# Expert blocks reach their rows through a slot table of row numbers, in place of a padded table of copied rows

### What does this kernel compute?

```python
def moe_ffn(h, w_group, b_group, w_router, b_router, w_gate, w_up, w_down):
    """Hierarchical MoE: top-1 expert group, then top-2 SwiGLU experts within that group."""
    ...
    eid = (g_top * EXPERTS_PER_GROUP + e_top).reshape(-1).astype(jnp.int32)
    w_f = wts.reshape(-1)
    order = jnp.argsort(eid)
    ...
    xs = x_pad[slot_tok].reshape(n_blocks, MOE_BLOCK, d)

    def expert_block(args):
        xb, e = args
        hid = jax.nn.silu(xb @ w_gate[e]) * (xb @ w_up[e])
        return hid @ w_down[e]

    ys = lax.map(expert_block, (xs, blk_expert)).reshape(n_slots, d)
    out = jnp.zeros((n + 1, d), ys.dtype).at[slot_tok].add(ys * slot_w[:, None].astype(ys.dtype))
    return out[:n].reshape(shp)

def trunk_layer(...):
    ...
    x = x + mod_x[2] * mixer_output(fx, ox, zx, onorm_g, w_out)
    x = x + mod_x[5] * moe_ffn(modulate(rmsnorm_2(x, norm2_g), mod_x[3], mod_x[4]),
                               w_group, b_group, w_router, b_router, w_gate, w_up, w_down)
    ...

def reference(...):
    x = first_block(...)      # state-space mixer, convolution, squared-ReLU MLP
    return second_block(...)  # trunk_layer (Fourier and gated delta mixers, then moe_ffn), final norm
```

### Which lines change?

The token rows are stored once, in their order, in a DRAM table of 512 rows. A table of one float32 for each slot is filled early with a number out of range, and after routing eight indirect DMAs scatter the 1024 numbers `512 * r + token` (r: first or second choice) into it. One indirect DMA then fetches the slots of all blocks (38 rows of 64 numbers) to SBUF. TensorE transposes them into PSUM, and VectorE makes of them the row numbers for each block, in pieces of half or quarter rows. Each block now fetches token rows with one indirect DMA, and writes its outputs with another, straight to row `512 * r + token` of an output table of 1024 rows; indices beyond the bound are skipped. The closing gather becomes eight plain DMAs of 128 successive rows. The output table alone is zeroed (4 MB; before, 12 pieces of 6144 KB), and rows of the last four experts stay zero in it. Five small constant tables and the step that made gather indices fall away, four small tables are new. The seven blocks of 16 slots now have 32, the number of possible overflow blocks goes from 21 to 19, and no block loads more rows than it has tokens. TensorE waits for the row numbers before its second down projection.

```diff
...
-NOV = 21
+NOV = 19
 FIXED = 3
 LATE = 4
 RANK_BLOCKS = [1] * FIXED + [3, 2, 2, 2, 2] + [1] * (NE - FIXED - 5)
-RANK_ROWS = [CAP] * 14 + [32] * 7 + [16] * 7 + [32] * LATE
-CAP_STEPS = ((2.5, 128.0), (3.5, -64.0), (7.5, -64.0), (13.5, -32.0), (20.5, -16.0), (27.5, 16.0))
+RANK_ROWS = [CAP] * 14 + [32] * (NE - 14)
+CAP_STEPS = ((2.5, 128.0), (3.5, -64.0), (7.5, -64.0), (13.5, -32.0))
...
-ROWS_IN = [16 * sum(PARTS[m] for m in range(FIXED, n + 1) if m % 4 == n % 4) for n in range(NBLK)]
-ROWS_OUT = [16 * sum(PARTS[m] for m in range(n + 1) if m % 2 == n % 2) for n in range(NL)]
+ROWS_IN = [16 * ((n - FIXED) // 4 + 1) for n in range(NBLK)]
+ROWS_OUT = [16 * (n // 2 + 1) for n in range(NL)]
...
-ZPIECES = 12
-ZROWS = XROWS // ZPIECES
+NOWHERE = 1048576.0
...
-        xs = nc.dram_tensor("expert_rows", [XROWS, D], F32, kind="Internal").ap()
+        token_rows = nc.dram_tensor("token_rows", [T, D], F32, kind="Internal").ap()
+        expert_out = nc.dram_tensor("expert_out", [2 * T, D], F32, kind="Internal").ap()
+        slot_table = nc.dram_tensor("slot_table", [XROWS], F32, kind="Internal").ap()
+        table_init = at(184, 1)[:, 0:XROWS // P]
+        block_slots = at(176, 1)[0:NBLK, 0:CAP]
+        slots_f = at(192, 1)[:, 0:2 * NBLK]
+        slots_x = at(172, 1)[:, 0:4 * NBLK]
+        block_index = at(192, 1)[:, 2 * NBLK:6 * NBLK].bitcast(I32)
+        ov_slot = at(192, 1)[:, 6 * NBLK:6 * NBLK + 1]
+        ov_f = at(192, 1)[:, 6 * NBLK + 1:6 * NBLK + 3]
+        ov_index = at(192, 1)[:, 6 * NBLK + 3:6 * NBLK + 5].bitcast(I32)
+        block_at = at(192, 1)[:, 6 * NBLK + 5:6 * NBLK + 6]
+        block_row = at(192, 1)[:, 6 * NBLK + 6:6 * NBLK + 7].bitcast(I32)
...
-        def zero_rows(sp, j):
-            if j == 0:
-                sp.wait_ge(sem("zero_ready"), 1)
-            dst = xs[ZROWS * j:ZROWS * (j + 1)].rearrange("(p r) (u c) -> p (r u) c", p=P, u=2)
-            sp.dma_start(dst, zero[:].unsqueeze(1).to_broadcast([P, 2 * ZROWS // P, 512])).then_inc(sem("xs_zeroed"), 16)
+        def zero_out(sp):
+            sp.wait_ge(sem("zero_ready"), 1)
+            dst = expert_out.rearrange("(p r) (u c) -> p (r u) c", p=P, u=2)
+            sp.dma_start(dst, zero[:].unsqueeze(1).to_broadcast([P, 4 * T // P, 512])).then_inc(sem("rows_stored"), 16)
...
+            for k in range(KT):
+                sp.wait_ge(sem("xm_ready"), k + 1)
+                sp.dma_start(token_rows[P * k:P * k + P], xm[k]).then_inc(sem("rows_stored"), 16)
             released(0)
             load(8, 2)
...
         def pool_experts(pool):
-            pool.wait_ge(sem("xs_zeroed"), 16 * ZPIECES)
+            pool.wait_ge(sem("slots"), 16)
+            pool.wait_ge(sem("rows_stored"), 16)
             pool.wait_ge(sem("routed"), ROUTED["idx"])
+            table = slot_table.rearrange("(s o) -> s o", o=1)
             for k in range(KT):
-                pool.wait_ge(sem("xm_ready"), k + 1)
                 for r in range(2):
-                    pool.indirect_dma_start(xs, bass.IndirectOffsetOnAxis(ap=idx[:, r, k:k + 1], axis=0), xm[k], None).then_inc(
-                        sem("scattered"), 16)
-            pool.wait_ge(sem("scattered"), 16 * 2 * KT)
-            pool.wait_ge(sem("routed"), ROUTED["order"])
-
-            def rows_of(t, row, n, h, parts=2):
-                r = t[row:row + n] if isinstance(row, int) else t[bass.ds(row, n)]
-                return r[:, D // parts * h:D // parts * (h + 1)]
-
-            def first_row(n):
-                q, b, _ = BLOCKS[n]
-                e = q if q < FIXED else pool.value_load(order[0:1, q:q + 1], min_val=0, max_val=NE - 1)
-                return e * EROWS + CAP * b
+                    n = KT * r + k
+                    pool.indirect_dma_start(table, bass.IndirectOffsetOnAxis(ap=idx[:, r, k:k + 1], axis=0), C["token"][:, n:n + 1],
+                                            None).then_inc(sem("slots"), 16)
+            pool.wait_ge(sem("slots"), 16 + 16 * 2 * KT)
+            pool.wait_ge(sem("routed"), ROUTED["places"])
+            pool.indirect_dma_start(block_slots, None, slot_table.rearrange("(b s) -> b s", s=CAP),
+                                    bass.IndirectOffsetOnAxis(ap=block_row[0:NBLK], axis=0)).then_inc(sem("slots"), 16)
+
+            def pieces(t, parts):
+
+                return t.rearrange("t (h c) -> (t h) c", h=parts)
+
+            def fetch(dst, index, parts, done):
+
+                pool.indirect_dma_start(dst, None, pieces(token_rows, parts), bass.IndirectOffsetOnAxis(ap=index, axis=0),
+                                        bounds_check=T * parts - 1, oob_is_err=False).then_inc(done, 16)
+
+            def put(src, index, parts, done):
+
+                pool.indirect_dma_start(pieces(expert_out, parts), bass.IndirectOffsetOnAxis(ap=index, axis=0), src, None,
+                                        bounds_check=2 * T * parts - 1, oob_is_err=False).then_inc(done, 16)
 
             def load(n):
-                row, m = first_row(n), BLOCKS[n][2]
                 g = PARTS[n]
-                for h in range(g):
-                    o = P // g * h
-                    pool.dma_start(XE[n % 4][o:o + m, 0:D // g], rows_of(xs, row, m, h, g)).then_inc(sem(f"xe_loaded{n % 4}"), 16)
+                o = NBLK * (g == 4) + n
+                fetch(XE[n % 4][:, 0:D // g], block_index[:, o:o + 1], g, sem(f"xe_loaded{n % 4}"))
 
             def store(n):
-                row, m = first_row(n), BLOCKS[n][2]
                 g = PARTS[n]
-                for h in range(g):
-                    o = P // g * h
-                    pool.dma_start(rows_of(xs, row, m, h, g), YO[n % 2][o:o + m, 0:D // g]).then_inc(sem(f"ys_written{n % 2}"), 16)
+                o = 2 * NBLK + NBLK * (g == 4) + n
+                put(YO[n % 2][:, 0:D // g], block_index[:, o:o + 1], g, sem(f"ys_written{n % 2}"))
...
             def overflow(b):
                 row = pool.value_load(ovi[0:1, bass.ds(b + NOV, 1)], min_val=0, max_val=XROWS - CAP)
                 pool.wait_ge(sem("e_copied"), NBO)
-                pause(2 * b)
+                pause(3 * b + 1)
                 for h in range(2):
-                    pool.dma_start(XEO[64 * h:64 * h + 64], rows_of(xs, row, CAP, h)).then_inc(sem("ov_rows"), 16)
-                pool.wait_ge(sem("ov_dve"), b * 5 + 5)
-                pause(2 * b + 1)
-                for h in range(2):
-                    pool.dma_start(rows_of(xs, row, CAP, h), YO[0][64 * h:64 * h + 64]).then_inc(sem("ov_rows"), 16)
-                pool.wait_ge(sem("ov_rows"), b * 64 + 64)
-
+                    pool.dma_start(ov_slot[64 * h:64 * h + 64], table[bass.ds(row, CAP)]).then_inc(sem("slots"), 16)
+                pool.wait_ge(sem("ov_dve"), b * 9 + 4)
+                pause(3 * b + 2)
+                fetch(XEO, ov_index[:, 0:1], 2, sem("ov_rows"))
+                pool.wait_ge(sem("ov_dve"), b * 9 + 9)
+                pause(3 * b + 3)
+                put(YO[0], ov_index[:, 1:2], 2, sem("ov_rows"))
+                pool.wait_ge(sem("ov_rows"), b * 32 + 32)
+
+            pool.wait_ge(sem("rows_stored"), 16 + 16 * KT)
             pool.wait_ge(sem("e_pick"), FIXED)
+            pool.wait_ge(sem("routed"), ROUTED["index"])
             load(FIXED)
             for n in range(NL):
...
-            pool.wait_ge(sem("routed"), ROUTED["gather"])
             for j in range(2 * KT):
                 k, r = j // 2, j % 2
                 if j >= 3:
                     pool.wait_ge(sem("y_added"), j - 2)
-                pool.indirect_dma_start(YG[j % 3], None, xs, bass.IndirectOffsetOnAxis(ap=idx[:, 2 + r, k:k + 1], axis=0)).then_inc(
-                    sem(f"gathered{j % 3}"), 16)
+                row = T * r + P * k
+                pool.dma_start(YG[j % 3], expert_out[row:row + P]).then_inc(sem(f"gathered{j % 3}"), 16)
...
+                if n == 1:
+                    pe.wait_ge(sem("routed"), ROUTED["index"])
...
+            def slots_turned():
+
+                pe.wait_ge(sem("slots"), SLOTS_BACK)
+                for i, parts in enumerate((2, 4)):
+                    n = P // parts
+                    for h in range(parts):
+                        l = nc.tensor.matmul(PB[7][n * h:n * h + n, NBLK * i:NBLK * i + NBLK], block_slots[:, 0:n], ident[0:NBLK, 0:NBLK],
+                                             start=True, stop=True, tile_position=(0, n * h))
+                l.then_inc(sem("slots_turned"), 1)
 
             def pick(n, halves=(0, 1)):
 
@@ -2212,6 +2249,7 @@
             pick(2)
             hidden_turned(0)
             turn(1)
+            slots_turned()
             down(0)
...
+            do(TT(part, C["place"], key, ALU.mult))
+            do(V.tensor_reduce(block_at, part, AXX, ALU.add))
+            do(STT(block_at, block_at, float(EROWS // CAP), C["block"], ALU.mult, ALU.add))
+            V.tensor_copy(block_row, block_at).then_inc(sem("routed"), 1)
...
```

(98 more changed lines are left out.)

2 lines of the change are left out of this document (removed).

### What does the profiler show before the change?

One profiled execution on the slowest core, in us unless ns is written; L12 is line 12 of the kernel. 1 busy time (PEld: TensorE's weight loads), 2 busy tenths in 40 slices (PEclk: granted clock), 3 DMA queues, 4 the chain that ended last, 5 costly groups with the idle time before them and its releaser, 6 DMA issues.

```text
span 1890.4 us, 23067 instructions
## 1 busy us (share of the span) xinstructions
PE 1693.0 (90%) x8696; PEld 1051.9 (56%) x8696; DVE 992.8 (53%) x1817; ACT 298.2 (16%) x664; POOL 522.0 (28%) x460
## 2 busy tenths in 40 slices
PE   8999999998999999999999997999989987775355
PEld 4444444687888888888735556965423322232222
DVE  2598998438567664444568766663423322111125
ACT  2100010010123002210412334612100000000001
POOL 1344443244136533552000012100211122222120
PEclk9999999999999999998999997999999988887677
DMA  6968686862234445443101222262699999999996
GB/s 213 348 244 308 229 314 234 308 258 89 91 133 168 169 168 181 173 170 134 45 31 59 76 62 48 63 267 94 251 378 372 398 396 396 393 412 411 389 410 259
DMA packets 155435, 432.07 MB, mean 229 GB/s; under 512 B 23729, under 2 KB 31230, under 8 KB 146878
## 3 DMA queue, kind: packets, MB, share of 16 engines
q1 hardware_dynamic: 140511, 402.96, 56.8%
q0 software_dynamic: 10240, 22.17, 3.3%
q10 hardware_dynamic: 4576, 5.49, 0.9%
HBM read 337.16 MB, written 92.37 MB: 227 GB/s over the span
## 4 chain that ended last, share of the span: by engine, by line
PE 73%; DMA 12%; DVE 10%; issue 2%; ACT 2%; ACTq 1%; POOL 0%; DVEq 0%; POOLq 0%; SPq 0%
PE pb L649 26%; PE pb L823 20%; DMA arena<-in_w_up_dram 11%; PE pb L2109 7%; PE pb L986 3%; PE pb L2134 3%; PE pb L1120 3%; PE pb L2089 2%; PE pb L2099 1%; PE pb L2198 1%; PE pb L2081 1%; PE pb L2763 1%; PE pb L2709 0%; ACT arena L814 0%; PE pb L866 0%
## 5 line engine op out<-in xcount | busy, mean ns | idle before, releaser
L649 PE MATMUL pb<-arena 128*128 128x256 f32 x2464 | 535.4, 380 | 12.3 <-DVE arena L3188 6.0
L649 PEld LDWEIGHTS pb<-arena 128*128 128x128 f32 x2464 | 469.0, 191 | 78.5 <-issue 6.9
L823 PE MATMUL pb<-arena 128*128 128x512 f32 (+1 forms) x1136 | 470.4, 573 | 0.0
L823 PEld LDWEIGHTS pb<-arena 128*128 128x128 f32 x1136 | 214.8, 191 | 246.7 <-issue 242.6
L2109 PE MATMUL pb<-arena 128*64 128x512 f32 x640 | 158.7, 637 | 44.4 <-DMA arena<-in_w_up_dram 42.8
L2089 PE MATMUL pb<-arena 128*32 128x256 f32 x1088 | 80.4, 446 | 63.2 <-DMA arena<-in_w_up_dram 61.2
L747 DVE TENSOR_TENSOR arena<-arena,pb 128x512 f32<-128x512 f32 x98 | 67.4, 687 | 131.7 <-PE pb L649 130.5
L2037 POOL DMA_DIRECT2D expert_rows<-arena x96 | 48.6, 507 | 306.9 <-issue 273.3
L2109 PEld LDWEIGHTS pb<-arena 128*64 128x64 f32 x640 | 49.1, 145 | 134.3 <-issue 133.9
L2306 DVE TENSOR_TENSOR arena<-pb,sm 128x512 f32<-128x512 f32 x20 | 13.8, 692 | 172.4 <-PE pb L2081 172.4
L566 POOL TENSOR_TENSOR arena<-arena 128x1024 f32<-128x1024 f32 (+1 forms) x18 | 38.1, 2116 | 215.8 <-PE pb L649 166.4
(11 more groups left out here) (479 smaller groups left out, 1975.0 us busy)
## 6 DMA issues: line engine op xcount, KB each, us to landing
expert_rows<-zero SPq DMA_DIRECT2D x12, 6144.0 KB, 24.4
arena<-in_w_gate_dram SPq DMA_DIRECT2D x32, 2048.0 KB, 26.2
arena<-in_w_up_dram SPq DMA_DIRECT2D x32, 2048.0 KB, 21.5
arena<-in_w_down_dram SPq DMA_DIRECT2D x32, 2048.0 KB, 23.5
arena<-in_w_in_dram SPq DMA_DIRECT2D x16, 2048.0 KB, 9.1
arena<-in_w_ff_dram SPq DMA_DIRECT2D x16, 2048.0 KB, 10.8
arena<-in_w_mod_dram SPq DMA_DIRECT2D x12, 2048.0 KB, 7.8
arena<-in_w_out_dram SPq DMA_DIRECT2D x4, 2048.0 KB, 8.8
```

What stands on the lines that cost most here:

```text
L649: ins = nc.tensor.matmul(bank[:, 256 * p:256 * p + 256], l[:, j, P * p:P * p + P], r[:, j], start=(j == 0), stop=(j == nk - 1))
L823: l = nc.tensor.matmul(o, lhs[i], rhs[i], start=(i == 0), stop=(i == n - 1))
```

### What were the times without the change?

| | us |
|---|---|
| measured, median of 3 (lowest to highest) | 1891.99 (1890.54 to 1894.53) |
| span of the profiled execution | 1890.4 |
| PE busy in it | 1693.0 (90%) |
| VectorE, GpSimd, ScalarE busy | 992.8, 522.0, 298.2 |
| bytes moved by DMA | 432.07 MB, mean 229 GB/s |

### What happened to the run time?

New time over old: 0.9851, so faster.

| | before | after |
|---|---|---|
| measured, median of 4 (lowest to highest), us | 1893.26 (1890.54 to 1894.98) | 1865.49 (1861.74 to 1867.78) |
| span of the profiled execution, us | 1890.4 | 1866.1 |
| from the first pick matmul to the end of the span, us | 555.8 | 531.8 |
| bytes moved by DMA, MB | 432.07 | 353.66 |

The ratio is 0.9851, with a 95% interval of 0.9835 to 0.9867: 28 us faster. The two profiled executions differ by 24.3 us.

A forecast was written before the change was run, and what follows sets the result against it. The prediction took DMA to bound the expert part. Its terms, -14 (block rows) - 3 (scatter to store) + 2 (four-byte writes) + 2 (slip), sum to -13 us, giving 1879 us, range 1867 to 1891.

The forecast's parts named there:

- DMA sets the time of the expert part: Expert part, 1600 to 1700 us: 16 DMA engines always busy at 404 GB/s, PE has gaps and waits for weights.
- Row traffic of blocks falls from 12.99 to 7.9 MB, worth 14 us: Expert blocks' loads and stores: skipping empty slots saves 5.1 MB, at 2.8 us for each MB 14 us.
- weights keep their speed, and the change is worth only the row traffic that it removes: Expert part: worth is row traffic taken from a full weight stream, priced by GpSimd's queue at 2.8 us per MB.
- The scatter of rows turned into a plain store, 3 us: Row scatter of 4.2 MB becomes a 2.1 MB store: 6 us of DMA time, 3 us at DMA share 0.89.
- The four-byte writes into the slot table (2 us): Slot table scatters: 1024 writes of four bytes cost an estimated 2 us.
- a slip of the first down projection (2 us): Ahead of the first down projection: new chain just about fills 23 us; 2 us slip delays weight slot releases.
- Zeroing 71 MB less, 0 us: Zeroes lay in a stage where PE is the chain, so removing them is worth 0.
- The strongest way to the other side: Expert part: busiest DMA engine saves almost nothing, slot table reaches TensorE 10 us late; 1899 us; slower 0.13.

### Why the prediction had the right direction and was too small

The main cause of the 28 us is that each block's token rows now reach SBUF in one DMA over all 128 partitions, in place of two DMAs to 64 partitions each, or four to 32 or 16. Loads in parts lengthen packets of the stream of expert weights, and the full DMA engines move less. With the old loads alone put back into the changed kernel it took 1888.3 us, 22 us more than the changed one (give or take 4); with the old stores alone put back 1871.7 us, 6 us more (give or take 7). Together that is the 28 us.

Most of the 22 us is the price of the split. With padded rows loaded by one plain DMA per block the kernel took 1870.3 us. That is 18 us less than with the old loads, or 14 us (give or take 6) when each is set against the kernel before that was timed beside it. The packets agree: 16 KB weight packets took 644.4 ns on average with the old loads and 621.5 with one plain DMA, 4 KB packets 173.4 and 163.5. Over some 7200 and 14,600 packets on 16 engines that is 19 us (an estimate).

The rest is bytes. With empty slots no longer skipped (5.9 MB more, 0.9 MB of it more than the kernel before moved) it took 1876.7 us, 11 to 13 us more; for the 5.0 MB that the change really took away that is some 10 us, or 12 by the price that the old stores had.

Point by point, with the predicted number first:

- **DMA sets the time of the expert part.** Right. Its engines are full at 418 to 420 GB/s after, and the last weights land 27.2 us earlier.
- **Row traffic of blocks falls from 12.99 to 7.9 MB, worth 14 us.** The bytes were right (7.98 MB). The worth was somewhat high: it took 2.8 us a MB from the busy time of GpSimd's queue. Restoring the bytes of loads and stores cost 1.9 to 2.3 us a MB, restoring the old stores 2.5, so 10 to 12 us. That is within what the intervals leave open.
- **The step that failed: weights keep their speed, and the change is worth only the row traffic that it removes.** The prediction charged each queue with its own engine time. But the split loads also lengthened the weights' packets: 16 KB packets took 642 ns on average before and 622 after, 11.3% and 1.3% of them over 700 ns. Over 7235 such packets on 16 engines, 20 ns each is 9 us, and 6 ns on each of 14,600 packets of 4 KB is 5 us more. The sign stood in the trace before: for 10 us after the first row loads, with no store yet, the engines were full and moved 310 GB/s, where the changed kernel moved 391.
- **The scatter of rows turned into a plain store, 3 us.** Not seen on the path. The DMA share from 1340 to 1370 us fell from 0.89 to 0.55, and the time ahead of the first down projection did not change: the scatter had lain in time in which the weights waited for free slots.
- **The four-byte writes into the slot table (2 us) and a slip of the first down projection (2 us).** Both 0. No row and no run shows a cost for the writes. The projection starts at 1357.32 us, before at 1357.41, and the matmuls that turn the slot table run right ahead of it without a wait for the table:

```profile
1356.81 0.52 PE L2227 MATMUL pb<-cst,arena 38*64 38x38 f32 x12 
1357.25 3.65 PE L2159 MATMUL pb<-arena,zero 128*64 128x512 f32 x16
```

- **Zeroing 71 MB less, 0 us.** Right: the picks start at 1334.28 us, before at 1334.56.
- **The strongest way to the other side: skipping helps only some DMA engines, so the busiest saves nothing.** Not borne out. Filling the empty slots again cost 11 to 13 us, and the slot table was not late.

The predicted 1879 us missed by 14 us, and the measured time lies 1.5 us below the range.

Two pages of the Trainium skill together suggest a reason. "SBUF — State Buffer", section "Door 1: The DMA port swizzle", says that partitions 0 to 63 reach only 8 of the 16 ports through which DMA enters SBUF, and 64 to 127 the other 8. "DMA: Bandwidth & Descriptors", section "The descriptor swizzle", adds that in a transfer over 128 partitions each engine writes a port of its own. If a load to 64 partitions is spread over all engines, half of them would then write at ports where other engines write weights. The runs agree in what they can show: loads to part of the partitions lengthen packets of the weights and of the rows, one load over all of them does not. They don't show ports, nor which engines a load used, so this reason is argued and not shown.

Two things stay open. The old stores, which read from 64 partitions or fewer each, slowed no packets (16 KB packets 621.5 ns on average, and 6 us for 2.5 MB), so the slowing shows only with writes to SBUF, and why is not shown. And a single DMA to 64 partitions without its twin was not tried, so that two or four loads in a row are to blame, and not their width, is not excluded. Many DMAs in a row as such are not the reason, as the old stores were nearly as many.

### What carries over to other kernels?

Where a stream of weights fills the DMA engines, a side transfer can cost more than its bytes if it writes SBUF in parts of the partitions: try to write all 128 partitions in one DMA, even if that takes an index or another order of the pieces. Here that was worth 14 to 18 us, and as one plain DMA per block it needed no slot table; moving 5.0 MB less of rows was worth 10 to 12. When a DMA share near 1 goes with GB/s below the usual, look for what was issued just before; a sum that charges each queue with its own engine time misses what one queue does to another.

### What did the runs show of the hardware?

- Full DMA engines do not mean a full rate: at a share of 1.02 the kernel before moved 310 GB/s for 10 us, and 395 from 1500 to 1600 us; after, the same share from 1500 to 1600 us gives 420.
- Where the rows lie in DRAM made no difference that shows: with the rows of the empty slots strewn over 25 MB the kernel took 1876.7 us, with contiguous spans 1876.1 us.
- An index beyond the bound moves no row: the blocks' rows moved 7.98 MB for at most 1024 rows each way (8.39 MB), not the 13.9 MB of all slots. It is not quite free. From 1355 us on GpSimd's queue has 1402 packets of 8 or 16 bytes that are absent where nothing was skipped. They took 9.0 and 10.8 ns on average, together 0.9 us on 16 engines.
- Eight indirect scatters of 128 four-byte numbers landed in 3.4 us each (median), and the indirect fetch of 38 rows of 256 bytes in 2.6 us.
